# Local attention over nine key rows per query tile in place of ten, the last block of keys half filled

### Which function is being tuned?

```python
def _neighbourhood_attention(q, k, v, k_ctx, v_ctx, rpb):
    ...
    kh = min(NA_KH, rows)                                   # 8
    r = jnp.arange(rows)                                    # 16 rows
    row_start = jnp.clip(r - kh // 2, 0, rows - kh)
    row_idx = row_start[:, None] + jnp.arange(kh)[None, :]
    ...
    kg = k.reshape(B, rows, GRID_W, H, dh)[:, row_idx]
    vg = v.reshape(B, rows, GRID_W, H, dh)[:, row_idx]
    s_loc = jnp.einsum('brqhd,brjkhd->bhrqjk', qg, kg).astype(jnp.float32) * scale
    ...
    s_loc = jnp.where(col_in[None, None, None, :, None, :],
                      s_loc + bias[None].astype(jnp.float32), NEG_INF)
    s_ctx = jnp.einsum('brqhd,bchd->bhrqc', qg, k_ctx).astype(jnp.float32) * scale
    ...
    p = jax.nn.softmax(s, axis=-1)
    o = (jnp.einsum('bhrqjk,brjkhd->brqhd', p_loc, vg)
         + jnp.einsum('bhrqc,bchd->brqhd', p_ctx, v_ctx))
```

### Which lines change?

The window of the inner tiles has nine rows (576 columns) in place of ten. The context columns start at 576 in every tile. The fifth block of keys holds 64 keys in place of 128: its transpose still takes 128 columns, the upper 64 of which belong to the context, and the product with the values reads only its first 64 partitions.

```diff
-WIN = 10
+WIN = 9
...
+def key_columns(j):
+
+    return j * P if j < 5 else LOCAL + (j - 5) * P
+
+
+def block_rows(j):
+
+    return LOCAL - 4 * P if j == 4 else P
...
-                            mm = nc.tensor.transpose(psT[:, j * P:(j + 1) * P], prob[:, s % 3, j * P:(j + 1) * P], g.ident[:, :])
+                            mm = nc.tensor.transpose(psT[:, j * P:(j + 1) * P], prob[:, s % 3, key_columns(j):key_columns(j) + P], g.ident[:, :])
...
-                    mm = nc.tensor.matmul(psV[:, 0:2 * P], VV[:, b, v, :], PT[:, s % 2, j, :], start=(m == 0), stop=(m == len(both) - 1))
+                    r = block_rows(j)
+                    mm = nc.tensor.matmul(psV[:, 0:2 * P], VV[0:r, b, v, :], PT[0:r, s % 2, j, :], start=(m == 0), stop=(m == len(both) - 1))
```

### What does the profiler show before the change?

How to read it: one execution, slowest core, us unless ns; L and a number is a source line. 1 busy time by engine, 2 the same in 40 slices (tenths; PEclk the granted TensorE clock), 3 DMA queues, 4 the chain that set the end, 5 groups by cost and what they waited for, 6 DMA issues and landing times.

```text
span 2011.3 us, 27020 instructions
## 1 busy us (share of the span) xinstructions
PE 1940.5 (96%) x10516; PEld 1706.7 (85%) x10516; DVE 1128.6 (56%) x1852; ACT 715.2 (36%) x1284; POOL 700.7 (35%) x484
## 2 busy tenths in 40 slices
PE   8799999999989999989999999999999999999998
PEld 3799978988988899978888888888888888888898
DVE  5689785166655666427614855554444334453486
ACT  3512232355555555434422332222222222333242
POOL 0000000344443443214451234444444444455465
PEclk9899999999999999989999999999999999999999
DMA  7551333634344442346561132222222215544555
GB/s 304 183 176 50 108 118 131 168 87 98 91 103 96 105 100 62 127 160 198 153 202 67 56 97 89 90 89 69 69 69 69 68 58 198 178 161 170 161 163 185
DMA packets 219024, 247.65 MB, mean 123 GB/s; under 512 B 36753, under 2 KB 169617, under 8 KB 217873
## 3 DMA queue, kind: packets, MB, share of 16 engines
q1 hardware_dynamic: 218896, 245.93, 39.4%
HBM read 185.33 MB, written 60.56 MB: 122 GB/s over the span
## 4 chain that ended last, share of the span: by engine, by line
PE 81%; DVE 9%; DMA 4%; issue 2%; ACT 2%; POOL 1%; SPq 0%; POOLq 0%; DVEq 0%; ACTq 0%
PE ps_all L144 71%; PE ps_all L1050 2%; PE ps_all L1027 2%; PE ps_all L1036 2%; DMA w_raw<-w_in_dram 2%; DVE mod_acc L643 1%; DMA wmod_then_mixers<-w_mod_dram 1%; PE ps_all L445 1%; DMA branch_and_gates<-branch_dram 1%; DVE X L2436 1%; DVE X L2430 1%; DVE AL L2440 1%; DVE softmax_cols L1186 1%; DVE prob L1176 1%; DVE sumsq L2557 0%
## 5 line engine op out<-in xcount | busy, mean ns | idle before, releaser
L144 PE MATMUL ps_all<-AH,w_hi 128*128 128x448 f32 (+3 forms) x1672 | 606.5, 363 | 27.5 <-DVE wmod_then_mixers L652 9.4
L144 PE MATMUL ps_all<-AL,w_hi 128*128 128x448 f32 (+3 forms) x1672 | 593.7, 355 | 0.0
L144 PE MATMUL ps_all<-AH,w_lo 128*128 128x448 f32 (+3 forms) x1672 | 593.3, 355 | 0.0
L144 PEld LDWEIGHTS ps_all<-AH,w_hi 128*128 128x128 f32 x1672 | 319.0, 191 | 57.4 <-DVE wmod_then_mixers L652 9.7
L144 PEld LDWEIGHTS ps_all<-AH,w_lo 128*128 128x128 f32 x1672 | 318.4, 190 | 28.8
L144 PEld LDWEIGHTS ps_all<-AL,w_hi 128*128 128x128 f32 x1672 | 319.4, 191 | 26.3
L2542 DVE TENSOR_TENSOR AL<-hidden_in,AH 128x512 fp32r<-128x512 f32 (+1 forms) x66 | 139.4, 2117 | 137.7 <-ACT AH L2202 137.6
L2504 DVE TENSOR_TENSOR quarter<-ps_all,quarter 128x512 f32<-128x512 f32 x140 | 96.6, 690 | 177.8 <-PE ps_all L144 175.6
L2333 POOL TENSOR_TENSOR slot_lo<-w_pair,slot_hi 128x512 fp32r<-128x512 f32 x96 | 130.4, 1381 | 174.9 <-ACT slot_hi L2172 174.9
L1232 POOL TENSOR_TENSOR w_lo<-w_raw,w_hi 128x1024 fp32r<-128x1024 f32 x21 | 50.3, 2397 | 380.1 <-ACT w_hi L1073 380.1
L144 PE MATMUL ps_all<-AH,slot_hi 128*128 128x256 f32 (+1 forms) x384 | 129.6, 338 | 1.1 <-DVE hidden L2475 1.1
(11 more groups left out here) (231 smaller groups left out, 3744.5 us busy)
## 6 DMA issues: line engine op xcount, KB each, us to landing
w_down_rows<-w_down_dram SPq DMA_DIRECT2D x44, 512.0 KB, 4.1
w_raw<-w_in_dram SPq DMA_DIRECT2D x42, 512.0 KB
wmod_then_mixers<-w_mod_dram SPq DMA_DIRECT2D x20, 1024.0 KB, 8.1
w_pair<-w_gu_dram SPq DMA_DIRECT2D x20, 1024.0 KB, 5.3
hidden<-quarter SPq DMA_DIRECT2D x50, 256.0 KB, 2.1
branch_and_gates<-gates SPq DMA_DIRECT2D x16, 768.0 KB, 4.4
w_raw<-w_down_dram SPq DMA_DIRECT2D x22, 512.0 KB, 3.7
hidden_in<-hidden SPq DMA_DIRECT2D x44, 256.0 KB, 4.0
```

The costliest lines, as they stand in the source:

```text
L144: mm = nc.tensor.matmul(out, w, a[:, k, cols[0]:cols[1]], start=(first and part == 0), stop=(last and part == 2))
```

### What were the times without the change?

| what | value |
|---|---|
| time, median of three runs | 2015.59 us (2012.38 to 2016.62) |
| the profiled execution's own time | 2013.09 us |
| its span in the trace | 2011.3 us |
| TensorE matmuls (PE) busy | 1940.5 us (96% of the span) |
| VectorE (DVE) busy | 1128.6 us (56%) |
| ScalarE (ACT) busy | 715.2 us (36%) |
| GpSimd (POOL) busy | 700.7 us (35%) |
| mean granted TensorE clock, as a share of the full one | 0.987 |

### What was expected?

The prediction took TensorE to bound attention. Gains of 2.5 us (1.5 scores, 1 softmax) against 1.5 us for the half-height product gave 1 us less than 2015.59: 2014.5 us, range 2008 to 2023 us.

### What happened to the run time?

Change in run time: +0.44%.

The changed kernel takes 2025.20 us (median of ten runs, 2022.72 to 2028.81) where the kernel before, run beside it, takes 2015.62 us: a ratio of 1.0044, 95% interval 1.0034 to 1.0055. It is 9.6 us slower. The profiled execution spans 2023.0 us against 2011.3.

A forecast was written before the change was run, and what follows sets the result against it.

The forecast's parts named there:

- TensorE sets the pace of attention: Attention between 420 and 840 us: bound by TensorE, its matmuls busy for 403.26 of 420.00 us.
- the price of the half-height product among full-height ones: Value products: a half-height one standing between full-height ones was set to cost 1.5 us.
- the gains: Score matmuls and softmax in 32 of 80 steps: 1.5 us and 1 us saved, 2.5 us together.
- the strongest way to slower: Value products: half height cannot overlap full-height neighbours, 10.2 us lost, about 2023 us; slower by over 0.2% had chance 0.28.
- narrowing two score matmuls from 128 to 64 columns: Scores on TensorE: halving the pair's 0.17 us would give 2.7 us over 32 steps; about half, 1.5 us, expected.
- The savings in the softmax: Softmax passes at 576 columns: together 0.15 us a step, 4.8 us over 32 steps.
- bias and maximum: Softmax pass of 814 ns at 640 columns and 680 at 512: 576 should save about 67 ns.
- the exponential: Softmax pass of 829 ns: loses at most a tenth, 83 ns.
- What of them reaches the end: Softmax savings: two steps of lead hide the chain behind the gate products; 1 us of 4.8 counted on the path.

### Why was the prediction wrong?

The main cause: the fifth block's value product fills 64 of TensorE's 128 rows between products that fill all 128, and every change of height costs about 0.19 us. Otherwise the weights of a product start loading 0.003 us after the product before it has started, 0.115 us ahead of their own product; at a change they start 0.208 and 0.309 us after it, only 0.002 us ahead of their own. Why the load is not started earlier, no run shows. Two changes in each of 32 inner tiles come to 12.3 us (0.385 us a tile). With the ten-row window kept and only that product cut to 64 rows, the kernel took 2027.00 us, 10.3 us more than the kernel before beside it; with the nine-row window kept and the product put back to 128 rows it took 2016.02 us against 2016.74 (the upper 64 rows then add a term that the reference does not have, so this kernel serves for its time alone).

Point by point:

- That TensorE sets the pace of attention was right. From 420 to 840 us it is busy for 406.76 us of the kernel after, the other engines got shorter work in all their changed passes, and the kernel became slower by TensorE's extra time.
- The step that failed is the price of the half-height product among full-height ones. The prediction set it at 1.5 us for the whole kernel and gave no working for it; it measured 12.3 us. With this term the gains and the loss nearly cancelled (2015.59 less 1 us is 2014.6; 2014.5 was written). The mechanism had been written down, as the strongest way to slower, and nearly at its size: 0.16 us of lost overlap on either side, 64 times, 10.2 us. Measured were 0.19 us a change. That case came to 2023 us because it also counted 2.5 us of gains; the kernel took 2025.20 us.
- The 1.5 us expected from narrowing two score matmuls from 128 to 64 columns were nothing. The six score matmuls of an inner tile take 0.920 us in both kernels. The first of the narrowed pair gives way 0.03 us earlier, and the full-width matmul two places on starts its successor 0.03 us later (0.20 us in place of 0.17).
- The savings in the softmax were right for bias and maximum (67 ns expected, 814 to 747 ns measured) and smaller than the upper bound for the exponential (83 ns at most, 829 to 776 ns measured). What of them reaches the end was set at 1 us; with the nine-row window at full height the ratio was 0.9996 (0.9982 to 1.0011), in which 1 us can neither be seen nor ruled out.
- The time rose by 9.6 us (95% interval 6.9 to 11.1), not by the 12.3 us that the value products lost. TensorE's waits for the other engines during attention were 18.1 us before and 14.7 after, 3.4 us less. With the half-height product alone they were 15.6 us, with the nine-row window at full height 16.2: the slower products and the shorter softmax may each have saved some waiting. These are single executions, so how the difference divides stays open. With the half-height product alone the loss was 10.3 us, and its interval (6.5 to 12.9) holds the 12.1 us of extra value products.

Issuing the half-height product twice in each inner tile of the ten-row kernel tells the change of height from the product. Side by side, with two changes a tile, the kernel took 2030.80 us, 3.8 us more than with one alone, which is the distance of two starts (0.118 us, 32 times). Apart, with four changes a tile, the value products were busy 12.6 us longer, 0.197 us for each added change, and the kernel took 2038.89 us.

The Trainium skill, in "TensorEngine Tiling (Array Packing)", "Key Properties", says: "Changing tiling mode (not just tile) drains the TensorE". The trace agrees in kind: at a change of height a load of weights starts 0.13 us after the loads before it ended (655.99 to 656.12 us), and 0.19 us are lost. By its record the product before still runs for 0.07 us then, so whether the engine drains fully is not shown. No run shows that a 64-row product among 128-row ones is such a change of mode; that is our reading. The Trainium skill also says, in "TensorE: Matmul & The Clock Gate", "Step-by-step: what each phase is for", that the time to load weights follows the count of columns and not of rows. Here too the trace agrees, with 183 ns for a load of 64 rows and 186 to 189 for 128: half the rows saved no load time that could have paid for the change.

### What carries over to other kernels?

In these runs a matmul that contracts over 64 partitions was no cheaper than one over 128 (one more of them next to another cost 0.118 us, the distance of two full-height ones), and it makes the stream around it dearer at each change of height. Where a block is half filled, keep the full height and let zeros fill the rest, as the kernel before does with its masked tenth row. Or put the half-height products next to each other, so that they pay for two changes together, as two of them did here. On an engine that is 96% busy, price a new shape by what it does to the overlap with its neighbours, not by its instruction count or its columns.

### What did the runs show of the hardware?

- A change between 128-row and 64-row matmuls cost 0.19 us with 256 columns. It stretches the two starts around it: 0.209 and 0.223 us at a change to 64 rows, 0.203 and 0.226 back to 128, in place of 0.118. With a single 64-row product the two changes share a start: 0.209, 0.310 and 0.222 us. Two 64-row products in succession cost only 0.118 us more than one.
- At such a change the weights started loading 0.002 us ahead of their own matmul, in place of 0.115.
- A pair of score matmuls cut from 128 to 64 columns left the time of their group of six at 0.920 us: the 0.03 us that the pair gave up came back at the next matmul.
